# First half of the outputs of two dense down products as seven half-size products on TensorE, with operand sums on VectorE and GpSimd

### Which function is being tuned?

```python
D_MODEL, SEQ, D_FF = 1024, 256, 2816

def conv_ffn(f, w_gate, w_up, conv_w, conv_b, w_down):      # first block, 256 tokens
    ...
    return (jax.nn.silu(conv) * (f @ w_up)) @ w_down

def _swiglu(h, w_gate, w_up, w_down):                       # second block, layer 0,
    return (jax.nn.silu(h @ w_gate) * (h @ w_up)) @ w_down  # 256 stream and 256 context tokens

# first block:          h  = h  + conv_ffn(...)
# second block, dense:  xl = xl + g2 * _swiglu(hl, ...);  xc = xc + cg2 * _swiglu(hc, ...)
```

### Which lines change?

The first group of each product (the first 512 outputs) becomes a group of kind "S": the 2 x 2 blocks of weights (even or odd feature tile, first or second 256 outputs) and of tokens (even or odd feature tile, first or second half of the tokens) are multiplied by seven products of half the size in all three directions, and not eight. VectorE makes the four weight sums of each chunk, three of them in place in the ring; GpSimd makes the four token sums of each chunk; the seven products add up over the chunks in seven banks, from which ScalarE and VectorE put the four quarters together and add them to the residual. The token halves are 128 tokens wide in the first block and 256 in layer 0. The side product's six column blocks, all beside the first group before, go three beside the first and three beside the second group, the first three a half per chunk; GpSimd issues their loads between token sums. The context norm goes to the last group in layer 0's case as well. Two small methods that only name a bank and a semaphore count are left out below.

```diff
@@ -1290,6 +1290,8 @@
             if gi >= 2:
 
                 self.wait_emptied(pe, gi - 2)
+            if gi == 1 and groups[0]["kind"] == "S":
+                groups[0]["product"].wait_emptied(pe)
             if gi >= 1:
                 for norm in groups[gi - 1].get("beside", ()):
                     norm.taken(pe)
@@ -1303,7 +1305,9 @@
                     _, nk, width = pr.weights[i]
                     pr.wait_tile(pe, i)
                     w = pr.slot(i)
-                    if g["kind"] == "F":
+                    if g["kind"] == "S":
+                        last = g["product"].chunk(pe, i - self.start[gi])
+                    elif g["kind"] == "F":
                         late = self.heads.LATE if self.heads and gi == 0 else ()
                         final = late[-1] if late else total - 1
                         parts = [[k for k in range(nk) if k0 + k not in late], [k for k in range(nk) if k0 + k in late]]
@@ -1349,7 +1353,9 @@
             side.turn_rows(pe, self.side_bank())
 
     def gpsimd(self, pool):
-        if self.side:
+        if self.groups[0]["kind"] == "S":
+            self.groups[0]["product"].gpsimd(pool, self)
+        elif self.side:
             self.side.load(pool)
 
     def vector(self, dve):
@@ -1359,6 +1365,9 @@
         if side:
             side.set_picks(dve)
         for gi, g in enumerate(groups):
+            if g["kind"] == "S":
+                g["product"].vector(dve, self).then_inc(self.evs["vector"].sem, 1)
+                continue
             for norm in g.get("beside", ()):
                 norm.root_and_scale(dve, self.banks(gi + 1)[norm.bank])
             for s in self.sums[gi]:
@@ -1390,6 +1399,9 @@
         if self.heads:
             self.heads.scalar(act)
         for gi, g in enumerate(self.groups):
+            if g["kind"] == "S":
+                g["product"].scalar(act)
+                continue
             for norm in g.get("beside", ()):
                 norm.square(act, self.arrived(norm))
             for norm in g.get("beside", ()):
@@ -1765,6 +1777,187 @@
                      (self.silu, 2 * self.n), (self.times, 2 * self.n)):
             q.advance(n)
         self.pr.arena.free("sum165", "sum16", "product1_0", "product1_1", *(f"up{q}" for q in range(4)))
+
+class SevenDown:
+
+    ORDER = ("1", "2", "5", "6", "7", "3", "4")
+    SIGNALLED = ORDER[:-1]
+    SUMS = ("11", "u", "t", "11 put", "22", "u3", "22 put", "12", "21", "12 put")
+    BANK = {"1": 4, "2": 5, "5": 6, "6": 0, "7": 1, "3": 2, "4": 3}
+
+    def __init__(self, pr, hidden, toks, rows, gates):
+        self.pr, self.nc, self.hidden, self.toks, self.rows, self.gates = pr, pr.nc, hidden, toks, rows, gates
+        self.n_tok = toks[0].stop - toks[0].start
+        self.base = pr.taken
+        self.n = -(-D_FF // (TILE_K * P))
+        n = 2 * self.n_tok
+        self.first = pr.arena.take("down_sum", 2, SEQ)
+        self.last_out = pr.arena.take("down_out", n)
+        c = pr.counted
+        self.made, self.copied = c("out_tile_made").part(len(self.SIGNALLED) * self.n), c("out_tile_emptied_by_scalar").part(1)
+        self.added = c("out_tile_emptied_by_vector").part(len(self.SUMS))
+        self.wsum, self.tsum = c("w_summed").part(4 * self.n), c("tokens_ready").part(4 * self.n)
+
+    def share(self, squares):
+        n = 2 * self.n_tok
+        flat = squares.rearrange("p k n t -> p (k n t)")
+        self.p1, self.u, self.t, out = (flat[:, i * n:(i + 1) * n] for i in range(4))
+        self.c = [out, self.last_out]
+
+    def pairs(self, c):
+        return min(TILE_K, D_FF // P - TILE_K * c) // 2
+
+    def number(self, c, p):
+        return self.made.at(len(self.SIGNALLED) * c + self.SIGNALLED.index(p) + 1)
+
...
+    def A(self, c, out, k):
+        return self.pr.slot(self.base + c)[:, k:2 * self.pairs(c):2, out * SEQ:(out + 1) * SEQ]
+
+    def S1(self, c):
+        return self.first[:, 0:self.pairs(c)]
+
+    def B(self, c, k, tok):
+        a = TILE_K * c
+        return self.hidden[:, a + k:a + 2 * self.pairs(c):2, self.toks[tok]]
+
+    def T(self, c, i):
+        flat = self.pr.hT[:, 4 * (c % 2) + i - 1, 0:self.pairs(c) * self.n_tok]
+        return flat.rearrange("p (k t) -> p k t", t=self.n_tok)
+
...
+    def product(self, pe, c, p, a, b):
+        n = self.n_tok
+        for j in range(2):
+            for k in range(self.pairs(c)):
+                last = self.nc.tensor.matmul(self.bank(p)[:, j * n:(j + 1) * n], a[:, k, j * P:(j + 1) * P], b[:, k],
+                                             start=c == 0 and k == 0 and j == 0, stop=c == self.n - 1 and k == self.pairs(c) - 1 and j == 1)
+        if p in self.SIGNALLED:
+            last.then_inc(self.made.sem, 1)
+        return last
+
+    def chunk(self, pe, c):
+        self.product(pe, c, "1", self.A(c, 0, 0), self.B(c, 0, 0))
+        self.product(pe, c, "2", self.A(c, 0, 1), self.B(c, 1, 0))
+        pe.wait_ge(self.wsum.sem, self.wsum.at(4 * c + 1))
+        pe.wait_ge(self.tsum.sem, self.tsum.at(4 * c + 1))
+        self.product(pe, c, "5", self.S1(c), self.T(c, 1))
+        pe.wait_ge(self.wsum.sem, self.wsum.at(4 * c + 3))
+        pe.wait_ge(self.tsum.sem, self.tsum.at(4 * c + 2))
+        self.product(pe, c, "6", self.A(c, 0, 0), self.T(c, 2))
+        pe.wait_ge(self.tsum.sem, self.tsum.at(4 * c + 3))
+        self.product(pe, c, "7", self.A(c, 1, 0), self.T(c, 3))
+        pe.wait_ge(self.wsum.sem, self.wsum.at(4 * c + 4))
+        self.product(pe, c, "3", self.A(c, 0, 1), self.B(c, 1, 1))
+        pe.wait_ge(self.tsum.sem, self.tsum.at(4 * c + 4))
+        return self.product(pe, c, "4", self.A(c, 1, 1), self.T(c, 4))
+
+    def wait_emptied(self, pe):
+        pe.wait_ge(self.copied.sem, self.copied.at(1))
+        pe.wait_ge(self.added.sem, self.out("t"))
+
+    def weight_sums(self, dve, c):
+        nc = self.nc
+        self.pr.wait_tile(dve, self.base + c)
+        if c:
+            dve.wait_ge(self.made.sem, self.number(c - 1, "5"))
+        nc.vector.tensor_tensor(self.S1(c), self.A(c, 1, 0), self.A(c, 1, 1), ALU.add).then_inc(self.wsum.sem, 1)
+        nc.vector.tensor_tensor(self.A(c, 1, 0), self.A(c, 0, 0), self.A(c, 1, 0), ALU.subtract).then_inc(self.wsum.sem, 1)
+
+    def weight_sums_in_place(self, dve, c):
+        nc = self.nc
+        dve.wait_ge(self.made.sem, self.number(c, "1"))
+        dve.wait_ge(self.wsum.sem, self.wsum.at(4 * c + 1))
+        nc.vector.tensor_tensor(self.A(c, 0, 0), self.S1(c), self.A(c, 0, 0), ALU.subtract).then_inc(self.wsum.sem, 1)
+        dve.wait_ge(self.made.sem, self.number(c, "2"))
+        dve.wait_ge(self.wsum.sem, self.wsum.at(4 * c + 3))
+        nc.vector.tensor_tensor(self.A(c, 0, 1), self.A(c, 0, 1), self.A(c, 0, 0), ALU.subtract).then_inc(self.wsum.sem, 1)
+
+    def token_sums(self, pool, lin, c):
+        nc = self.nc
+        if c >= 2:
+            pool.wait_ge(lin.used.sem, lin.used.at(c - 1))
+        b11, b12, b21, b22 = self.B(c, 0, 0), self.B(c, 0, 1), self.B(c, 1, 0), self.B(c, 1, 1)
+        nc.gpsimd.tensor_tensor(self.T(c, 1), b12, b11, ALU.subtract).then_inc(self.tsum.sem, 1)
+        pool.wait_ge(self.tsum.sem, self.tsum.at(4 * c + 1))
+        nc.gpsimd.tensor_tensor(self.T(c, 2), b22, self.T(c, 1), ALU.subtract).then_inc(self.tsum.sem, 1)
+        nc.gpsimd.tensor_tensor(self.T(c, 3), b22, b12, ALU.subtract).then_inc(self.tsum.sem, 1)
+        pool.wait_ge(self.tsum.sem, self.tsum.at(4 * c + 2))
+        nc.gpsimd.tensor_tensor(self.T(c, 4), b21, self.T(c, 2), ALU.subtract).then_inc(self.tsum.sem, 1)
+
+    def gpsimd(self, pool, lin):
+        side, halves = lin.side, 2 * len(lin.sums[0])
+        if side:
+            side.load_half(pool, 0)
+            side.load_half(pool, 1)
+        self.token_sums(pool, lin, 1)
+        for c in range(2, self.n):
+            if side and c - 2 < halves:
+                side.load_half(pool, c)
+            self.token_sums(pool, lin, c)
+        if side:
+            for i in range(2 + min(halves, self.n - 2), 2 * side.n):
+                side.load_half(pool, i)
+
+    def add_out(self, dve, i, tile, tok):
+        nc, n, x = self.nc, self.n_tok, self.pr.xT
+        for j in range(2):
+            src, dst = self.c[i][:, j * n:(j + 1) * n], x[:, tile + j, self.rows[tok]]
+            if self.gates:
+                last = nc.vector.scalar_tensor_tensor(dst, src, self.gates[tok](tile + j), dst, ALU.mult, ALU.add)
+            else:
+                last = nc.vector.tensor_tensor(dst, src, dst, ALU.add)
+        return last
+
+    def vector(self, dve, lin):
+        nc, side = self.nc, lin.side
+        halves = [(s, half) for s in lin.sums[0] for half in range(2)]
+        for c in range(self.n):
+            self.weight_sums_in_place(dve, c)
+            if c + 1 < self.n:
+                self.weight_sums(dve, c + 1)
+            for s, half in halves[c:c + 1]:
+                side.sum_half(dve, s, half)
+        n, end = 2 * self.n_tok, self.n - 1
```

(59 more changed lines are left out.)

### What does the profiler show before the change?

The page is one execution under the profiler, slowest core; times in us unless marked ns, Lnnn a source line. Parts: engine busy times, 40 slices in busy tenths (PEclk is TensorE's granted clock), DMA queues, the critical chain, the costliest instruction groups (busy, mean ns, idle before and its releaser), DMA issues. The chain is left out here.

```text
span 2594.3 us, 55089 instructions
## 1 busy us (share of the span) xinstructions
PE 2502.3 (96%) x24405; PEld 1596.2 (62%) x24405; DVE 1083.2 (42%) x2172; ACT 407.2 (16%) x929; POOL 183.1 (7%) x209
## 2 busy tenths in 40 slices
PE   8999999999998899999999998899999999999998
PEld 6658988864556578887487557745343443434534
DVE  3684467325776466785833675431001010010102
ACT  1320100112353320000002434220000000000000
POOL 1000000000003101211100003120000000000000
PEclk9999999999999999999999999999999999999999
DMA  9445466522220114443743240489999999999997
GB/s 337 151 163 178 135 223 226 176 90 97 81 75 4 37 64 136 142 145 112 241 162 123 88 123 4 159 331 377 416 414 411 417 409 417 411 411 416 410 417 277
DMA packets 189501, 584.10 MB, mean 225 GB/s; under 512 B 26000, under 2 KB 41100, under 8 KB 172890
## 3 DMA queue, kind: packets, MB, share of 16 engines
q1 hardware_dynamic: 162899, 511.16, 52.2%
q0 software_dynamic: 16016, 59.04, 6.4%
q10 hardware_dynamic: 10359, 10.47, 1.3%
HBM read 570.89 MB, written 9.76 MB: 224 GB/s over the span
## 5 line engine op out<-in xcount | busy, mean ns | idle before, releaser
L3306 PE MATMUL bank<-work 128*32 128x512 f32 (+1 forms) x4608 | 437.9, 539 | 1.8 <-DMA work<-in_moe_w_up 1.5
L1323 PE MATMUL bank<-normed,weight_ring 128*128 128x256 f32 (+2 forms) x1760 | 360.9, 365 | 5.0 <-PEq L2835 2.2
L1323 PEld LDWEIGHTS bank<-normed,weight_ring 128*128 128x128 f32 x1760 | 307.5, 191 | 55.5 <-issue 16.7
L3306 PEld LDWEIGHTS bank<-work 128*32 128x32 f32 x4608 | 150.2, 110 | 283.8 <-issue 277.2
L1323 PE MATMUL bank<-work,weight_ring 128*128 128x256 f32 (+2 forms) x1104 | 281.9, 415 | 4.4 <-PEq L3029 2.2
L746 PE MATMUL bank<-normed,weight_ring 128*128 128x256 f32 (+1 forms) x832 | 266.2, 480 | 0.0
L1323 PEld LDWEIGHTS bank<-work,weight_ring 128*128 128x128 f32 x1104 | 208.1, 191 | 74.7 <-issue 52.2
L256 DVE SCALAR_TENSOR_TENSOR work<-work,small 128x512 f32<-128x512 f32 x336 | 239.6, 754 | 18.0 <-DMA work<-in_mod_w 11.3
L3525 DVE TENSOR_TENSOR work<-bank,work 128x512 f32<-128x512 f32 (+1 forms) x48 | 27.0, 617 | 509.9 <-PE bank L3306 509.9
L746 PEld LDWEIGHTS bank<-normed,weight_ring 128*128 128x128 f32 x832 | 158.8, 192 | 106.1 <-issue 94.1
L3320 PE MATMUL bank<-work 128*32 128x256 f32 x3072 | 167.4, 379 | 0.0
(11 more groups left out here) (392 smaller groups left out, 2424.3 us busy)
## 6 DMA issues: line engine op xcount, KB each, us to landing
work<-in_moe_w_gate SPq DMA_DIRECT2D x64, 1024.0 KB, 19.4
work<-in_moe_w_down SPq DMA_DIRECT2D x64, 1024.0 KB, 13.8
work<-in_mod_w POOLq DMA_DIRECT2D x48, 1024.0 KB, 5.7
work<-in_moe_w_up SPq DMA_DIRECT2D x64, 768.0 KB, 14.2
weight_ring<-in_w_in SPq DMA_DIRECT2D x40, 1024.0 KB, 5.5
weight_ring<-in_moe_w_up SPq DMA_DIRECT2D x32, 1024.0 KB, 22.3
work<-in_moe_w_up SPq DMA_DIRECT2D x32, 1024.0 KB, 21.6
weight_ring<-in_moe_w_down SPq DMA_DIRECT2D x32, 1024.0 KB, 18.5
```

The costliest lines, as they stand in the source:

```text
L1323: last = nc.tensor.matmul(self.banks(gi)[j][:, to], w[:, k, j * P:(j + 1) * P], a, start=k0 + k == 0, stop=k0 + k == final)
L3306: last = nc.tensor.matmul(self.bank[3 * up + a][g * R:(g + 1) * R, 0:n].rearrange("p (b j) -> p b j", j=R), xg[:, a, k], w[:, g], start=k ...
```

### What were the times without the change?

| what | before |
|---|---|
| median of 3 timed runs | 2594.42 us (2592.91 to 2601.33) |
| profiled execution, its own time | 2596.51 us |
| span of its profile | 2594.3 us |
| PE busy | 2502.3 us (96%) |
| DVE busy | 1083.2 us (42%) |
| ACT busy | 407.2 us (16%) |
| POOL busy | 183.1 us (7%) |
| first block's down product on PE | 465.4 to 541.9 us |
| layer 0's down product on PE | 1227.4 to 1384.1 us |

### What did the forecast say?

The prediction took TensorE to bound both products: 13 us less work, minus 3 us and 9 us of waits for VectorE, left about 1 us gained. It forecast 2593 us, likely between 2587 and 2600.

### Did it help?

Change in run time: +0.33%.

| what | before | after |
|---|---|---|
| median of 20 timed runs each | 2594.89 us | 2604.77 us |
| ratio to the kernel before | 1 | 1.0033, 95% interval 1.0025 to 1.0041 |
| profiled execution, its own time | 2596.51 us | 2597.65 us |
| span of its profile | 2594.3 us | 2595.8 us |
| first block's down product on PE | 76.5 us | 82.0 us |

The account below looks back on a forecast made before the run.

Parts of the forecast that it names:

- TensorE's work falls by 13 us: First groups of both products: 154 half-token matmuls replace 88, saving 3.7 us in the first product, 9.5 us in the second.
- The second gain: Layer 0's product, first group: 308 records of 0.217 us make 66.8 us, 9.5 us less than 352 such records.
- 3 us of waits in the first product: First product's first group: TensorE loses some 2.5 us waiting for VectorE's in-place sum and about 0.5 us at the end.
- the longer weight sum: First product: the longer of VectorE's two opening weight sums, priced at 1.2 us of some 1.9 us for both.
- The 0.5 us at the group's end: End of the first product's first group: about 0.5 us lost until banks are free.
- 9 us of waits in layer 0's product: Layer 0's product: 4.5 us lost through the late first side load and 4.5 us through the last chunk's side half.
- The wait behind the last side half: Layer 0's product, last chunk: a 5.8 us side half ahead of the sums that free banks costs 4.5 us.
- The other 4.5 us: Layer 0's product, chunk 1: first side load, issued near 9.5 us behind token sums, delays VectorE's next sum by 4.5 us.
- That the norm behind the second group would absorb the late side halves: Layer 0's product: later side halves make the second group's evacuation some 7 us late, which the norm just absorbs.
- The sum: Both products together: 13 us gained less 3 and 9 us of waits leaves about 1 us gained.
- The opposing case in the prediction: VectorE and GpSimd slow each other: 2 us more per second-product chunk, norm waits, 2606 us; slower by over 0.3% had 0.17.

Follow-up runs that it names:

- VectorE's order mended in both places: Changed kernel with gains after the first chunk's sums, last side half after the outputs, and token sums left out: 2584.73 us, ratio 0.9965 to the kernel before.
- both moves in VectorE's order: Changed kernel with gains made after the first chunk's sums and the last chunk's side half after the outputs: 2593.23 us, ratio 1.0001 to the kernel before.

### Why was the prediction wrong?

**The main cause.** GpSimd's token sums slow VectorE's operations that run beside them, TensorE waits for VectorE, and its clock falls behind the longer waits. With the token sums left out and all else kept, the kernel took 2588.5 us, ratio 0.9986 to the kernel before where the change has 1.0033: 12 us, more than the change lost. With the token sums made but their results not used, the ratio stayed at 1.0031. So it is the work of GpSimd beside VectorE and not a late result. Weight sums of 128 x 512 on VectorE took 0.69 us with no GpSimd sum beside them and, in layer 0's product of the changed kernel, 1.75 to 1.85 us on average for three of the four kinds; sixteen small gain operations took 2.2 us without and 6.2 us beside GpSimd's sums.

The Trainium skill, in "SBUF — State Buffer", section "Who interferes with whom", says that a VectorE instruction with two inputs in SBUF contends with a GpSimd instruction that reads SBUF, and that one with at most one SBUF input, outside the modes that use both ports, does not. The traces agree with both halves: weight sums of two SBUF inputs take 1.75 us beside token sums of 1.71 us, and in the kernel before a VectorE sum with one input in PSUM took its usual 0.68 us (from 998.11 us) beside a GpSimd sum of 1.26 us (from 998.28 us), no longer than one of 1.27 us that ran alone (from 1198.55 us).

**TensorE's work falls by 13 us: right.** The forecast was 34.5 us for the first group of the first product and 66.8 us for that of layer 0's. With no token sums and VectorE's order mended in both places, the groups took 36.1 and 68.2 us, the rest being slow records at their start, and the kernel 2584.7 us, 9 us less than before by its ratio of 0.9965. In the trace after, records of 128 columns follow each other at 0.112 us, as forecast. The second gain was put at 9.5 us, against 352 records at the first product's pace; the group had measured 75.8 us, so it was 9.0.

**3 us of waits in the first product: the step that failed most.** The forecast was a wait of 2.5 us and 0.5 us more at the group's end. The order on VectorE was seen, two weight sums and the gains ahead of the sum that TensorE needs, but they were priced at durations from the kernel before. For the gains, no GpSimd sum ran beside them there. For the longer weight sum the 1.2 us was a mean of two unlike operations of the same shape, and it hid that the kernel before showed the slowing already. Timeline, before:

```profile
1195.04 1.65 POOL L1759 TENSOR_TENSOR work<-work 128x512 f32<-128x512 f32 x1 [2.13 <-DVE work L1679]
1195.48 1.76 DVE L1643 TENSOR_TENSOR weight_ring<-weight_ring 128x512 f32<-128x512 f32 x1
...
1209.03 0.69 DVE L1643 TENSOR_TENSOR weight_ring<-weight_ring 128x512 f32<-128x512 f32 x1
```

Beside a GpSimd sum it took 1.76 us, alone 0.69. Measured after the change: gains of 6.2 us for 2.5 forecast, a wait of 4.58 us for 2.5. And the forecast had no term for the clock. The first group took 43.6 us; less the wait and the 34.5 us of work, 4.5 us are left, and they are records at the lower level: 1.7 us before the wait (a granted clock of 0.63) and 2.8 us behind it (0.56 in the 6.5 us that follow). What lowered the clock before the wait is not shown: the kernel with no token sums and its order mended had 1.6 us of such records, the one with the token sums made and unused had none. So 9 us were lost for 3 forecast. The 0.5 us at the group's end did not come.

**9 us of waits in layer 0's product: half right.** The wait behind the last side half was forecast at 4.5 us and was 4.24 us; behind it the clock was 0.50 for 3.4 us, which was not counted. With that half summed after the outputs, the wait was gone, the kernel took 2596.4 us, and 1.5 us came back at the norm. The other 4.5 us, for the first side load behind GpSimd's sums, did not come: the first loads were issued at 1233.3 us, 6.5 us in and not 9.5, and VectorE did not wait for a load in this group. In its place stood waits of 1.43, 0.30 and 0.59 us inside the chunks, which vanished without the token sums. That the norm behind the second group would absorb the late side halves, so that they cost nothing, held: TensorE did not wait there.

**The sum.** 13 us less 12 was to leave 1 us. By the profile the first product lost 9 us for a gain of 3.7, and layer 0's lost 6.6 us of waits in its first group and some 5 us of slow records, 3.1 of them behind the last wait (its 240 records made a stretch of 55.07 us, and one of 51.96 with that half summed later), for a gain of 9. The opposing case in the prediction, VectorE and GpSimd slowing each other, 2606 us, was the right mechanism. That its figure came close to the measured 2604.8 us is luck: it was made of 2 us of waiting in every chunk of layer 0's product and a wait at the norm, where the chunks waited 2.3 us in all and the norm not at all, while the first product, which it left out, lost 6 us more than forecast.

**What stays open.** With both moves in VectorE's order and the token sums kept, the kernel took 2593.2 us, ratio 1.0001, although its profiled execution, the fastest of ten, had products 3 us shorter than before. The median granted clock was 0.993 over its ten runs and 0.995 over those of the kernel before on that chip; where in the other executions the clock was lower was not seen.

### What carries over to other kernels?

Work moved to GpSimd is not free for VectorE: price VectorE's operations beside it at the longer duration, which here was about that of GpSimd's own operation, and look above all at runs of small operations in front of a sum that TensorE waits for. Where a row gives a mean, look at the single durations behind it: a mean of 1.2 us was 1.76 us beside GpSimd and 0.69 us alone. A saving of one matmul in eight, 13 us here, is small enough that two waits of 4 to 5 us with the slow records behind them undo it, so count both. When a long side task is cut into pieces to fit between chunks, the last chunk is the wrong place for a piece, for what follows it frees the banks.

### What did the runs show of the hardware?

- Sixteen VectorE operations on 128 x 2 elements took 2.2 us with no GpSimd sum beside them, also where a GpSimd fill of a tile ran beside them (2.18 us in the kernel before), and 6.2 to 6.5 us beside GpSimd's sums, in five kernels. Eight of them in layer 0's product took 1.1 us without token sums and 3.2 to 5.4 us beside them: the smallest operations suffered the largest factors, up to nearly five.
- A wait of TensorE costs more than itself when its clock falls. Behind waits of 4.58 and 6.11 us records of 128 columns came at half the pace; behind one of 2.54 us they came at full pace, and behind one of 2.81 us, in another product, 16 records of 256 columns made a stretch of 5.30 us for 3.72. The wait's length alone does not tell: behind the same 2.13 us of idle time ahead of the first product, 16 records took 2.53 us to the next start in the profile of the change (464.81 to 467.34 us) and 1.86 us in that with no token sums (465.52 to 467.38 us).
- Records of 128 columns follow each other at 0.112 us and records of 256 columns at 0.217 us, although a weight load's record lasts 0.19 us: weights loaded for every 128 columns cost the float32 products some 3% of their pace, no more.
